# Token gathering by fp32 one-hots that carry the norm's scale, x2 stored in chunk order, a ring of 23 units, in a one-core mixer and MoE block

**Trace summary.** How to read it: one execution, slowest core, us unless ns; L and a number is a source line. 1 busy time by engine, 2 the same in 40 slices (tenths; PEclk the granted TensorE clock), 3 DMA queues, 4 the chain that set the end, 5 groups by cost and what they waited for, 6 DMA issues and landing times.

```text
span 1037.6 us, 13335 instructions
## 1 busy us (share of the span) xinstructions
PE 964.5 (93%) x5672; PEld 401.5 (39%) x5672; DVE 206.7 (20%) x595; ACT 155.1 (15%) x270; POOL 24.3 (2%) x24
## 2 busy tenths in 40 slices
PE   8999999999999999889899898898989999899896
PEld 6655533333333333323333333333333333333332
DVE  2082532111111111101111111110111111111012
ACT  2051411111111111101111101011111011111113
POOL 0600000000000000000000000000000000000000
PEclk9999899999999999999999999999999999999999
DMA  9997589999999999999999999999999999999994
GB/s 342 370 425 326 203 337 402 424 427 428 428 431 431 430 431 433 428 435 432 431 432 432 431 431 433 431 432 432 431 433 430 424 433 428 427 429 428 426 424 179
DMA packets 26096, 423.86 MB, mean 409 GB/s; under 512 B 3153, under 2 KB 4050, under 8 KB 6002
## 3 DMA queue, kind: packets, MB, share of 16 engines
q1 hardware_dynamic: 24962, 422.08, 96.2%
q10 hardware_dynamic: 1104, 1.32, 0.4%
HBM read 422.34 MB, written 1.05 MB: 408 GB/s over the span
## 4 chain that ended last, share of the span: by engine, by line
PE 57%; DMA 39%; DVE 1%; ACT 1%; issue 1%; SPq 0%; DVEq 0%; ACTq 0%
DMA ring<-in_w_mlp 38%; PE ps L1281 31%; PE ps L1300 10%; PE ps L1068 3%; PE ps L1144 3%; PE ps L1328 2%; PE ps L1231 2%; PE ps L1024 1%; PE ps L1058 1%; PE ps L1128 1%; DMA ring<-in_w_in 1%; ACT v_sb L614 1%; PE ps L1049 1%; PE ps L1167 1%; PE ps L1222 0%
## 5 line engine op out<-in xcount | busy, mean ns | idle before, releaser
L1281 PE MATMUL ps<-ring,v_sb 128*64 128x512 f32 x2040 | 460.8, 607 | 35.8 <-DMA ring<-in_w_mlp 35.2
L1281 PEld LDWEIGHTS ps<-ring,v_sb 128*64 128x64 f32 x2040 | 152.7, 140 | 327.0 <-issue 310.3
L1300 PE MATMUL ps<-ring,v_sb 128*64 128x512 f32 x1024 | 226.8, 595 | 21.3 <-ACT v_sb L614 21.3
L962 DVE COPY pick_now<-pick 96x64 bf16 (+1 forms) x31 | 5.9, 191 | 683.9 <-PE ps L1281 683.9
L1300 PEld LDWEIGHTS ps<-ring,v_sb 128*64 128x64 f32 x1024 | 70.6, 137 | 156.9 <-issue 128.0
L610 ACT ACTIVATE feat_t<-feat_t 128x512 f32<-128x512 f32 x32 | 20.2, 630 | 474.9 <-DVE feat_t L908 474.9
L1328 PE MATMUL ps<-y_sb,scatter 64*128 64x512 f32 x256 | 63.6, 615 | 0.3 <-issue 0.3
L1231 PEld LDWEIGHTS ps<-hot,spare 128*128 128x128 bf16 x1488 | 52.0, 118 | 23.6 <-issue 23.6
L1231 PE MATMUL ps<-hot,spare 128*128 128x64 bf16 x1488 | 55.3, 198 | 0.0
L616 ACT ACTIVATE y_sb<-ps 128x512 f32<-128x512 f32 x32 | 19.1, 597 | 230.0 <-PE ps L1300 230.0
L610 ACT ACT_TABLE_LOAD x32 | 41.1, 1283 | 8.1 <-DVE n_extra L950 7.5
(11 more groups left out here) (192 smaller groups left out, 417.1 us busy)
## 6 DMA issues: line engine op xcount, KB each, us to landing
ring<-in_w_mlp SPq DMA_DIRECT2D x67, 4096.0 KB, 20.4
ring<-in_w_mlp SPq DMA_DIRECT2D x35, 2048.0 KB, 19.8
ring<-in_w_mlp SPq DMA_DIRECT2D x45, 1024.0 KB, 13.2
ring<-in_w_in SPq DMA_DIRECT2D x4, 2048.0 KB, 17.0
ring<-in_w_out_heads SPq DMA_DIRECT2D x1, 2048.0 KB, 23.5
ring<-in_w_out_gate SPq DMA_DIRECT2D x2, 1024.0 KB, 9.1
ring<-in_w_in SPq DMA_DIRECT2D x1, 1024.0 KB, 10.4
x_sb<-in_x SPq DMA_DIRECT2D x2, 512.0 KB, 10.8
```

The source lines that it names most:

```text
L1281: last = mm(up_ps[64 * j:64 * j + 64, i, :], gathered_t[:, k, :], up_cols(weights, i, j), start=False, stop=(k == U1 - 1))
L1300: last = mm(y_ps[64 * j:64 * j + 64, :], act_t[:, 2 * i + b, 64 * j2:64 * j2 + 64], units(unit)[:, at + 512 * j:at + 512 * j + 512], start ...
```

**Timings so far.**

- measured time: 1039.83 us (1039.21 to 1040.81)
- profiled execution: 1039.33 us, span 1037.6 us, granted clock 0.982
- PE busy: 964.5 us (93%)
- PEld / DVE / ACT / POOL busy: 401.5 / 206.7 / 155.1 / 24.3 us
- moved by DMA: 423.86 MB, mean 409 GB/s
- chain that ended last: PE 57%, DMA 39%, DVE 1%, ACT 1%, issue 1%

**Computes.**

```python
x = x + jnp.concatenate([g_out, d_out], axis=-1) @ w_out[l]          # x2
x = x + moe(rms_norm(x, ffn_norm_g[l]), router_w[l], router_b[l],
            w_mlp1[l], b_mlp1[l], w_mlp2[l], b_mlp2[l])
return rms_norm(x, final_norm_g)
# moe: 32 experts, top 4 of each token, softmax over the four
    logits = (hf @ router_w + router_b).astype(F32)
    top_v, top_e = lax.top_k(logits, TOP_K)
    gate = jax.nn.softmax(top_v, axis=-1).astype(h.dtype)
    ...
    def expert_block(args):
        tok, gt, e = args
        a = hf[tok] @ w1[e] + b1[e]          # w1[e]: 1024 x 2048, w2[e]: 1024 x 1024
        a_glu = jnp.minimum(a[:, ::2], SWIGLU_LIMIT)
        a_lin = jnp.clip(a[:, 1::2], -SWIGLU_LIMIT, SWIGLU_LIMIT)
        act = a_glu * jax.nn.sigmoid(SWIGLU_ALPHA * a_glu) * (a_lin + 1)
        return (act @ w2[e] + b2[e]) * gt[:, None]
```

**Change tried.** x2 is kept in the row order of the 128-wide chunks (the residual write permutes it, the last residual turns it back and writes to ring units of its own), so that a chunk is contiguous. The bf16 parts are gone: `hot` becomes fp32 and holds the token's norm scale instead of 1, and it multiplies x2 itself. The first expert's gather is done by groups of chunks, of which the later ones stand between its up products; for the other experts `hot` is the stationary side and the rows come out untransposed, are copied to SBUF, and are turned by four transposes. The router puts four chunks side by side on 32 rows each, and a product with `fold` adds them. The SBUF of the parts becomes a 23rd ring unit (SPARE), loaded once the gate's transposes are done, and unit H, which held one piece before, now is used by the placed pieces like the others; the loads of b2 and of the last gain come later. Filler matmuls stand in the routing. Single pieces end at piece 40 instead of 48, and 12 experts instead of 10 are placed.

```diff
-RING = 22
-ONES_TO, PAIRS_TO, PLACED = 4 * UNITS, 6 * UNITS, 10
+RING = 23
+ONES_TO, PAIRS_TO, PLACED = 40, 6 * UNITS, 12
...
-    at_end = [(16, 1, H), (17, 2, SLAB + 2), (19, 1, SLAB + 4), (20, 1, SLAB + 5), (21, 1, SLAB), (22, 1, SLAB + 1),
-              (7, 1, TEMPS)]
+    at_end = [(16, 1, H), (17, 2, SLAB + 2), (19, 1, SPARE), (20, 1, SLAB + 4), (21, 1, SLAB + 5), (22, 1, SLAB),
+              (23, 1, SLAB + 1), (7, 1, TEMPS)]
...
-        runs = [u for u in range(0, RING, count) if H not in range(u, u + count) and u + count <= RING]
+        runs = [u for u in range(0, RING, count) if u + count <= RING]
...
-            frees = ((spatial_done, TT), (zu_done, TT), (heads_mixed, 1), ...
+            frees = ((spatial_done, TT), (zu_done, TT), (mix_turned, 4), (heads_mixed, 1), ...
...
-            def high(t):
...
-            def middle(t):
...
+            def logits_out(t):
+                act.wait_ge(router_done, t + 1)
+                s.activation(logit_parts[:, t, :], ps[:, 4 + t, 0:P], ACT.Copy).then_inc(logits_split, 1)
...
-            def split_rest(t, half):
...
-            def split_low(t, half):
...
             def one_hots(route):
                 for t in range(TT):
-                    ins = v.tensor_scalar(hot[:, t, :], slot_no[:, 0, :], route[:, t:t + 1], None, ALU.is_equal)
+                    ins = v.tensor_scalar(hot[:, t, :], slot_no[:, 0, :], route[:, t:t + 1], st(S_X2 + 2 * t + 1),
+                                          ALU.is_equal, ALU.mult)
...
+            def rows_out(n):
+                dve.wait_ge(gather_done, n)
+                dve.wait_ge(act_ready, n)
+                v.tensor_copy(rows_sb, ps[:, 2, :]).then_inc(rows_ready, 1)
...
             def router(t, half):
-                for k in range(4 * half, 4 * half + 4):
-                    last = mm(ps[:, 4 + t, 0:EXPERTS], feat_t[:, k, t * P:(t + 1) * P],
-                              router_w[:, k, :], start=(k == 0), stop=(k == KC - 1))
+                for q in range(4):
+                    rows = slice(q * EXPERTS, (q + 1) * EXPERTS)
+                    last = mm(ps[rows, 4 + t, 0:P], router_w[:, 4 * half + q, :],
+                              feat_t[:, 4 * half + q, t * P:(t + 1) * P], start=(half == 0), stop=(half == 1))
...
+            def fold_logits(t):
+                mm(ps[:, 2 + t, 0:EXPERTS], logit_parts[:, t, :], fold[:, :], start=True, stop=True).then_inc(logits_folded, 1)
...
+            keep_warm(4, 8)
             pe.wait_ge(chosen_ready, 2)
...
             up_bias(0)
+            keep_warm(4, 4)
...
             def gather(n):
                 pe.wait_ge(hot_ready, n + 1)
-                for k in range(KC):
-                    for t in range(TT):
-                        for part in range(3):
-                            last = mm(gather_ps[:, k, :], h_parts[t][:, part, chunk_cols(k)], hot[:, t, :], ...
+                for t in range(TT):
+                    for half in range(2):
+                        last = mm(ps[64 * half:64 * half + 64, 2, :], hot[:, t, :], x[:, t, half * 512:(half + 1) * 512],
+                                  start=(t == 0), stop=(t == TT - 1))
                 last.then_inc(gather_done, 1)
+            def turn_rows(n):
+                pe.wait_ge(rows_ready, n)
+                for r in range(W1_ROWS):
+                    last = turn(ps[:, 2, r * P:(r + 1) * P], rows_sb[:, r * P:(r + 1) * P])
+                last.then_inc(rows_turned, 1)
+            def gather_first(n):
+                bank, lo, hi = FIRST[n]
+                for k in range(lo, hi):
+                    for t in range(TT):
+                        last = mm(by_slot(bank)[:, k, :], x[:, t, chunk_cols(k)], hot[:, t, :], start=(t == 0), stop=(t == TT - 1))
+                last.then_inc(first_gathered, 1)
+            GATHER_AFTER = {0: 2, 1: 3, 3: 4}
...
                 turn_act(e)
+                if not last:
+                    turn_rows(e + 1)
```

More of the change, by code:

```diff
@@ L77, in laid_out @@
     return {name: np.ascontiguousarray(v) for name, v in arrays.items()}
-W1_HOME, W2_HOME, SLAB, ATTN, H, SINGLE, TEMPS = 0, 8, 12, 18, 20, 21, RING
+W1_HOME, W2_HOME, SLAB, ATTN, H, SINGLE, SPARE, TEMPS = 0, 8, 12, 18, 20, 21, 22, RING
 MAIN = ((0, 4, W1_HOME), (4, 4, W1_HOME + 4), (8, 4, W2_HOME))
@@ L97, in placement @@
     in_turn = []
-    piece = 23
+    piece = 24
     while piece < PLACED * UNITS:
@@ L126, in chunk_cols, with in_chunks, chunks_in_order @@
     def chunk_cols(k):
-        v, r = divmod(k, W1_ROWS)
-        return slice(P * W1_ROWS * v + r, P * W1_ROWS * (v + 1), W1_ROWS)
+        return slice(k * P, (k + 1) * P)
+    def in_chunks(half_row):
+        return half_row.rearrange("p (q r) -> p r q", r=W1_ROWS)
+    def chunks_in_order(half_row):
+        return half_row.rearrange("p (r q) -> p q r", r=W1_ROWS)
     def up_cols(row, i, j):
@@ L176, in hybrid_block_kernel @@
         extra = sb("extra", [P, 3, EXPERTS])
-        H_PARTS = 3 * D // 2
-        spare = sb("spare", [P, TT * H_PARTS])
-        h_parts = [spare[:, t * H_PARTS:(t + 1) * H_PARTS].bitcast(bf16).rearrange("p (q d) -> p q d", q=3) for t in range(TT)]
+        spare = units(SPARE)
+        SGU_AT, LAM_AT = TT * GM, TT * GM + GROUPS * P
+        logit_parts = sb("logit_parts", [P, TT, P])
+        fold = sb("fold", [P, EXPERTS])
         x = sb("x_sb", [P, TT, D])
@@ L256, in hybrid_block_kernel, with by_slot @@
         up_ps = ps[:, 0:2, :]
-        gather_ps = ps[:, 2, :].rearrange("p (k s) -> p k s", k=KC)
+        def by_slot(bank):
+            return ps[:, bank, :].rearrange("p (k s) -> p k s", k=KC)
+        FIRST = ((2, 0, 1), (3, 1, 2), (4, 2, 4), (5, 4, 6), (2, 6, KC))
         y_ps = ps[:, 3, :]
@@ L392, in _ @@
                 load_placed(sp, *job)
-            frees = ((spatial_done, TT), (zu_done, TT), (heads_mixed, 1), (heads_mixed, 1), (mixed_done, 3), (mixed_done, 4),
+            frees = ((spatial_done, TT), (zu_done, TT), (mix_turned, 4), (heads_mixed, 1), (heads_mixed, 1), (mixed_done, 3), (mixed_done, 4),
                      (router_done, TT))
@@ L413, in _ @@
                 load(sp, PLACED, k, count, unit).then_inc(main_in[n], 16)
+            sp.wait_ge(units_used, last_in[H] + 1)
+            sp.dma_start(b2_sb, a["b_mlp2"][0]).then_inc(late_in, 16)
+            sp.dma_start(final_g, bass.AP(a["final_norm_g"].tensor, 0, [[0, P], [1, D]])).then_inc(late_in, 16)
             with sp.Fori(PLACED + 1, EXPERTS - 1 - IN_PAIRS) as e:
@@ L469, in _ @@
                                      base=-part * EXPERTS, pattern=[[-1, EXPERTS]], channel_multiplier=1))
+            for part in range(4):
+                settle()
+                ins = g.affine_select(out=fold[:, :], in_=fold[:, :], compare_op=ALU.not_equal, fill=1.0,
+                                      base=-part * EXPERTS, pattern=[[-1, EXPERTS]], channel_multiplier=1)
+                if part < 3:
+                    step(ins)
+                else:
+                    ins.then_inc(consts, 1)
             pool.wait_ge(b1_in, 48)
@@ L805, in residual @@
                 c = slice(half * 512, (half + 1) * 512)
-                v.tensor_tensor(x[:, t, c], ps[:, 4 + n, :], x[:, t, c], ALU.add).then_inc(x2_ready, 1)
+                x_half = x[:, t, c].rearrange("p (r q) -> p r q", r=W1_ROWS)
+                v.tensor_tensor(x_half, in_chunks(ps[:, 4 + n, :]), x_half, ALU.add).then_inc(x2_ready, 1)
             def half_root(t):
@@ L931, in _ @@
             link(v.tensor_copy(routes[:, 0:EXPERTS, 2:4].rearrange("p e t -> p t e"), gated[:, :, :]))
+            for n in range(2, len(FIRST)):
+                first_out(n)
             dve.wait_ge(counts_done, 1)
@@ L996, in last_residual @@
                 c = slice(half * 512, (half + 1) * 512)
-                v.tensor_tensor(x[:, t, c], moe_ps(t, half), x[:, t, c], ALU.add).then_inc(x3_ready, 1)
+                v.tensor_tensor(x3[:, t, c].rearrange("p (q r) -> p q r", r=W1_ROWS),
+                                moe_ps(t, half).rearrange("p (q r) -> p q r", r=W1_ROWS),
+                                chunks_in_order(x[:, t, c]), ALU.add).then_inc(x3_ready, 1)
             def last_half_mean(t):
@@ L1194, in _ @@
             pe.wait_ge(router_in, 32)
+            router(0, 0)
+            router(0, 1)
             second_turn(2)
-            router(0, 0)
             second_turn(3)
-            router(0, 1)
+            pe.wait_ge(consts, 3)
+            fold_logits(0)
             router(1, 0)
             router(1, 1)
-            pe.wait_ge(consts, 2)
+            fold_logits(1)
             pe.wait_ge(filler_ready, 1)
@@ new lines, in gather @@
+                for t in range(TT):
+                    for half in range(2):
+                        last = mm(ps[64 * half:64 * half + 64, 2, :], hot[:, t, :], x[:, t, half * 512:(half + 1) * 512],
+                                  start=(t == 0), stop=(t == TT - 1))
+                last.then_inc(gather_done, 1)
+            def turn_rows(n):
```

(16 more changed lines are left out.)

129 lines of the change are left out of this document (42 added, 87 removed).

**Predicted.** From about 132 us the weights were taken to bound the kernel, at 431 GB/s and 29.2 us per expert. The terms 2.4 + 4.3 + 0.7 = 7.4 us gave 1032.4 us, range 1029.8 to 1035.4.

**After the run.** Change in run time: -0.22%.

The changed kernel takes 1037.6 us against 1039.55 us for the kernel before (medians of 20 runs each), a ratio of 0.9978 with a 95% interval of 0.997 to 0.9986: about 2.3 us faster by the ratio, not 7.4. The first expert starts earlier, but less of that reaches the end than was forecast.

What follows compares the result with a forecast made beforehand.

Steps and rivals of the forecast that it cites:

- The step that failed: Weights stream: from about 132 us the end moves only with when the stream becomes continuous and the bytes left then.
- 1 MB loaded ahead is worth 2.4 us: SPARE unit loaded in the first hole of the starved queue: 1.05 MB less afterwards, 2.4 us at 431 GB/s.
- The first expert starts 4.3 us earlier: Routing chain from 120.74 us: shorter splits, router and first gather start the first expert an estimated 4.3 us earlier.
- the 2.5 counted: First expert's gather: 2.75 us plus 0.6 us of waiting shrinks to one chunk and its copy, about 0.8 us.
- the two splits: Routing chain: about 0.75 us saved at the split at 123.96, as much at the one between the top-4 chains.
- its 0.4: Router, in the routing chain before the first expert: 0.4 us saved.
- What TensorE spends per expert is off the path: Experts from about 132 us: TensorE needs 26.3 us each, the stream 29.2 us, so TensorE's saving does not count.
- a saving: Each expert's gather: TensorE saves by replacing 48 small matmuls with four wide ones and four transposes; off the path.
- The hole at 149 to 158 us gives 0.7 us back: Stream at 319 to 356 GB/s there: worth up to 1.9 us, counted as 0.7 as b2 and last gain leave.
- The strongest way to the other side: Fp32 gather, copy, transposes push TensorE past 29.2 us per expert; at 4 us extra, 1065 us; slower chance 0.03.

**Why the prediction was wrong.**

The forecast was 1032.4 us with a range of 1029.8 to 1035.4; the kernel takes 1037.6 against 1039.55 us before, ratio 0.9978 (0.997 to 0.9986).

**The main cause.** The step that failed was that the end moves only with the moment at which the stream of weights becomes continuous and with the bytes then left. The stream does not become continuous there. Until about 276 us it runs out of units that TensorE has freed again and again: with 0 GB/s at 149 us, and down to 236 at 178 to 180 and 210 at 273 to 276. TensorE itself waits for weights for the first time at 474 us (419 before). Of the lead of 2.45 MB (5.7 us) that the changed kernel has at 136 us, 0.74 MB go at 149 us, where the stream stands still until the first expert's down product frees units, and 0.73 MB (1.7 us) are left at 496 us. So the releases of the first experts set what is left of the lead, and those hardly moved: the second expert starts at 155.19 us instead of 155.54. With 3 us of filler matmuls before the first expert's down product the kernel took 1040.64 us, ratio 1.0012 (1.0003 to 1.0021), 3.0 us more than without by the medians; with the same fillers before expert 18, where TensorE waits for weights, it took 1038.05 us, ratio 0.998 (0.997 to 0.999), the same as without. How much each later place takes is less certain, as these leads come from single traces: summed from 96 us on, as here, four traces of the changed kernel's code give 0.73 to 1.50 MB at 496 us, and summed from the start of the span, which counts what they are apart before, 0.50 to 1.15 MB.

**1 MB loaded ahead is worth 2.4 us: wrong.** The term was 1.05 MB less to load afterwards, 2.4 us. With the additional unit loaded only after the first release, 1.25 MB behind, the stream was level again at 156 us, and the kernel took 1038.51 us, ratio 0.9985 (0.9976 to 0.9994), 0.7 us above the changed kernel instead of 2.4. A lead in front of a place where the stream waits anyway is lost there. What the room in the 23rd unit is worth no run shows; the placement of the pieces loads it only once, with piece 19, since pairs fit into units 0 to 21 and groups of four into units 0 to 19.

**The first expert starts 4.3 us earlier: mis-sized, and then given back.** It started 3.3 us earlier, at 125.46 instead of 128.78. The one-chunk gather did shrink the start, by 2.3 us from the gather to the first up product (1.0 instead of 3.3), near the 2.5 counted; but the routing from the first logits to the gather fell only from 4.7 to 3.8 us, where 1.5 were counted for the two splits, and the router brought none of its 0.4 (first logits at 120.68 instead of 120.74). The logits of the second 128 tokens now come at 122.00 through a copy on ScalarE and the product with `fold`, and the chain that ended last runs through these. Above all, the estimate left out what the gathers cost that were moved between the up products: three times 1.04 us, in front of the first down product. With these three cut to one matmul each, the second expert started at 152.76 us and the lead at 496 us rose from 0.73 to 1.44 MB, 1.6 us (summed from the start 1.74 MB, against 0.50 to 1.15 in the four traces of the changed kernel's code); the time of 1036.5 us, ratio 0.9966 (0.9954 to 0.9979), goes that way, though its interval overlaps that of the changed kernel.

**What TensorE spends per expert is off the path: wrong for the bytes of the first six experts, right for the middle.** The prediction also called it a saving. An expert takes 26.56 us on TensorE instead of 26.29, because the four wide fp32 products take 0.25 us more than the 48 small bf16 ones; the four transposes fall into a wait for ScalarE. 26.56 is still under the stream's 29.2 us, and the forecast compared only these two. As long as the stream waits for releases, TensorE's pace counts. With half of the gather left out an expert took 25.77 us and the hole at 273 to 276 us (down to 210 GB/s) was gone; the lead at 496 us was 1.72 MB instead of 0.73 (summed from the start 1.60 MB, against 0.50 to 1.15). The time of that kernel, 1036.68 us, is 0.9 us lower by the medians but 0.3 us by the ratios (0.9975, 0.9966 to 0.9983), which can't be told from none. So the pace moved the bytes, and that it moved the time is not shown. For expert 18 the claim holds, as the 3 us of fillers there show. Before expert 24 the same fillers made the kernel about 2 us slower (1039.8 us, ratio 0.9996, 0.9986 to 1.0006): the product of the gates and b2 stands there too, and no wait for weights was left to fill; the trace shows 1 us of it in the stream, the rest is open.

**The hole at 149 to 158 us gives 0.7 us back: wrong in sign.** It is deeper now (0 GB/s in one slice of 1.25 us), since the stream arrives earlier at the same release. The small loads of b2 and the last gain did not vanish: they slow the stream to 380 GB/s at 456 to 466 us instead of 379 at 166 to 176.

**Not in the sum.** Fewer single pieces: with a pair waiting for two releases there is a hole at 178 us; with single pieces to 48 as before it is gone, with 0.46 MB more lead in the trace and 1036.99 us, neither clear of what traces and runs of the changed kernel's code differ by. And the tail: the last residual reads x2 in permuted order, 1.03 us instead of 0.68 for each of four adds, and the stretch from the last up products to the end grew from 24.5 to 25.5 us. With contiguous access it was 24.2 us and the kernel took 1035.78 us, 0.8 us less by the ratios.

**The sum as it came out, from the traces.** 5.7 us of lead at 136 us; 1.7 lost at 149; 2.3 lost net at 177, 210 and 266 to 286 us; 1.7 to 1.9 us left at the last weights (1011.13 instead of 1013.07); 0.9 given back in the tail; 1.0 us between the two spans. The medians of 20 runs differ by 2.0 us: single executions of the changed kernel lie between 1035.49 and 1039.67 us, and the traced ones are one each.

**What held.** The strongest way to the other side, TensorE passing 29.2 us per expert, did not come: it takes 26.56. The way from the first logits to the first up product is shorter (4.8 us instead of 8.0), and the middle of the kernel runs at 431 GB/s before and after. The Trainium skill, "HBM Reference", Specifications, gives about 425 GB/s for a core that streams alone; the trace agrees, with 431 GB/s in the stretch from 300 to 400 us.

The Trainium skill, "Perfetto Trace Analysis", Optimization Strategy, says that kernels can have several regimes in which the most contended engine changes, and that one should look for the gaps within each. The traces agree: 3 us of TensorE cost 3.0 us in the first expert and nothing that the time shows before expert 18.

**What to carry to other kernels.**

A stream that shows a full share in every coarse slice may still wait for the consumer's releases. Before counting a head start or a prefetch as won, follow it to the next place where the stream runs dry: it counts only if the releases there move as well. Price moved work where it lands, too: three gathers taken off the start were put in front of the very release that set the end. And a ring that shrinks later (23 units to a loop of 12) must be handed over in the order in which the loop needs its units: pairs to the end of the ring filled one hole, but the stream lost 2 MB at the handover and the kernel took 1041.19 us. Last, count how often an added buffer is really loaded: the 23rd unit here is loaded once, as groups of two and four don't reach it.

**What the runs showed of the hardware.**

- VectorE's fp32 add of 128x512 takes 1.03 us when one operand is read from SBUF in steps of 512 bytes (inner index over chunks), and 0.68 us when it is contiguous. The second residual, which reads PSUM in steps of 16 bytes and SBUF contiguously, takes 0.69 us before and after, so that permutation shows no cost. The Trainium skill, "SBUF — State Buffer", Door 1: The DMA port swizzle, says in a note that SBUF accesses that cross to a new 16-byte line each time pay a penalty; the 1.03 against 0.68 us agrees. The same note says that non-contiguous PSUM access slows matmuls; no run here has such a matmul changed alone, and for VectorE's read the 0.69 us shows no cost.
- Loading 0.66 MB of small tensors, one of them a row copied to all partitions, went with about 380 GB/s over 10 us instead of 431, at both places where it stood (166 to 176 us before, 456 to 466 us after).
- 48 bf16 matmuls of 64 columns (1.78 us) became four fp32 ones of 512 columns (1.94 us) and four fp32 transposes (0.65 us more in flight, hidden in a wait): fewer instructions, and more TensorE time.
